# Norm sums by token quarters, one modulation pair inside a norm, moved stores and loads

### What does this kernel compute?

```python
def _rmsnorm(x, g):
    xf = x.astype(jnp.float32)
    xf = xf * lax.rsqrt(jnp.mean(xf * xf, axis=-1, keepdims=True) + EPS)
    return xf.astype(x.dtype) * g
...
    for l in range(DEPTH):
        mod = (c_act @ p["w_ada"][l] + p["b_ada"][l])[:, None, :]
        shift_m, scale_m, gate_m, shift_f, scale_f, gate_f = jnp.split(mod, 6, axis=-1)
        h = _rmsnorm(x, p["g_norm_mix"][l]) * (1 + scale_m) + shift_m
...
        x = x + gate_m * m
        h = _rmsnorm(x, p["g_norm_ffn"][l]) * (1 + scale_f) + shift_f
        if l % 2 == 0:
            f = _swiglu(h, p["w_ffn_in"][l // 2], p["w_ffn_out"][l // 2])
        else:
            f = _moe_swiglu(h, p["w_router"][l // 2], p["b_router"][l // 2],
                            p["w_exp_in"][l // 2], p["w_exp_out"][l // 2])
        x = x + gate_f * f
    y = _rmsnorm(x, p["g_final"])
```

### What does the change do?

The sums of the norms and of the LayerNorms are made by four matmuls for a block, one for each quarter of 80 tokens, into bands of 32 rows; root and reciprocal work on 128x80, and four matmuls with a column of the identity spread the result over all rows in PSUM, which VectorE reads. Pair 10 of layer 0 has its weights in a scratch tile and its products around the dense layer's norm. The gate columns' stores go behind the tenth expert load, the caches' loads behind two more weight loads. The late rows are asked for after chunk 9 and not 12, the last expert chunk is ordered by output half, and the sample rows' residual is added by VectorE and not by TensorE.

```diff
-ADA_AT_FFN = {1: (0, 10), 4: (0, 11), 7: (1, 0), 10: (1, 1), 13: (1, 2), 16: (1, 3), 19: (1, 4), 21: (1, 5)}
+ADA_AT_NORM = (0, 10)
+LATE_AT = (5120, 2560)
+ADA_AT_FFN = {4: (0, 11), 7: (1, 0), 10: (1, 1), 13: (1, 2), 16: (1, 3), 19: (1, 4), 21: (1, 5)}
...
+        x_s = y_late[0:TS, 2, :]
+        late = (y_late[:, 0, :], y_late[:, 1, :], more[:, 2, D:2 * D])
...
+            if (l, k // 2) == ADA_AT_NORM:
+                buf = wide_flat[:, LATE_AT[k % 2]:LATE_AT[k % 2] + SLOT]
...
+        sum_q = py[:, 0:TQ]
+        rstd_rows = py[:, P:P + T]
...
-                        if l and j == 8:
-                            sp.wait_ge(mods_added, DEPTH * ADA_PAIRS)
-                            for s_ in range(2):
-                                for c in range(DC):
-                                    sp.dma_start(gate_dram[s_, c * P:(c + 1) * P].unsqueeze(1),
-                                                 mods[:, l, 40 + c, s_:s_ + 1]).then_inc(gate_stored, 16)
-                    if s == 1 and l == 0:
+                    if s == 3 and l == 0:
                         cache_loads()
...
+                def late_loads(h):
+                    m = ADA_AT_NORM[1]
+                    for dst, src in halves(ada_rows(l, 2 * m + h),
+                                           w3["ada"][l][:, 4 * h:4 * h + 4, ADA_COLS * m:ADA_COLS * (m + 1)], 4):
+                        sp.dma_start(dst, src).then_inc(late_full[h], 16)
+
                 for j in range(4):
                     n = ring_no["out", l, j]
                     load(n, cols(n, w3["out"][l], 2 * P * j))
+                    if l == ADA_AT_NORM[0] and j == 1:
+                        sp.wait_ge(tmp_free, tmp_before["short", l] + 4)
+                        late_loads(0)
                 if l % 2 == 0:
+                    sp.wait_ge(merged_ready, 4 * (l + 1))
+                    late_loads(1)
...
+                        if k == MSLOTS - 1:
+                            sp.wait_ge(mods_added, DEPTH * ADA_PAIRS)
+                            for i in range(2):
+                                for c in range(DC):
+                                    sp.dma_start(gate_dram[i, c * P:(c + 1) * P].unsqueeze(1),
+                                                 mods[:, l, 5 * DC + c, i:i + 1]).then_inc(gate_stored, 16)
...
-            for c, (dst, landed) in enumerate(((x_tok, early_rows), (y_late, late_rows))):
+            early = [x_tok[:, t, :] for t in range(3)]
+            for c, (dst, landed) in enumerate(((early, early_rows), (late, late_rows))):
                 if c == 1:
-                    pool.wait_ge(chunk_done, last * CPP + (ring_no["moe", 1, 0] + 12))
+                    pool.wait_ge(chunk_done, last * CPP + (ring_no["moe", 1, 0] + 9))
                     nc.gpsimd.sem_inc(late_asked, 1)
                 for t in range(3):
                     at = bass.IndirectOffsetOnAxis(ap=pos_i[0:rows[t], c, t:t + 1], axis=0)
-                    nc.gpsimd.indirect_dma_start(dst[0:rows[t], t, :], None, rows_dram[:, :], at).then_inc(landed, 16)
+                    nc.gpsimd.indirect_dma_start(dst[t][0:rows[t], :], None, rows_dram[:, :], at).then_inc(landed, 16)
...
+            def late_part(l, m, rs):
+
+                sums = ada_sums(l, m)
+                for r in rs:
+                    if r == 0:
+                        pe.wait_ge(mods_added, ADA_PAIRS * l + m)
+                    if r % 4 == 0:
+                        pe.wait_ge(late_full[r // 4], 32)
+                    v = ada_rows(l, 2 * m + r // 4)
+                    for b in range(4):
+                        ins = nc.tensor.matmul(sums[32 * b:32 * b + 32, :], c32[:, r, :],
+                                               v[:, r % 4, P * b:P * (b + 1)], start=(r == 0), stop=(r == 7))
+                if rs[-1] == 7:
+                    ins.then_inc(late_done, 1)
...
+            def quarter_sums(squares, is_first, is_last):
+
+                for g in range(4):
+                    ins = nc.tensor.matmul(sum_q[32 * g:32 * g + 32, :], ones[:, 0:32], squares[:, TQ * g:TQ * g + TQ],
+                                           start=is_first, stop=is_last)
+                return ins
+
+            def spread():
+
+                for g in range(4):
+                    ins = nc.tensor.matmul(rstd_rows[:, TQ * g:TQ * g + TQ],
+                                           ident[:, 32 * g:32 * g + 1].broadcast_to([P, P]), rstd_q[:],
+                                           start=True, stop=True)
+                return ins
+
             def norm_sums(k, blocks=range(DC)):
 
                 for c in blocks:
                     if c % 2 == 0:
                         pe.wait_ge(sq_ready, DC // 2 * k + c // 2 + 1)
-                    ins = nc.tensor.matmul(py[:, 0:T], ones[:], sq(k)[:, c, :], start=(c == 0), stop=(c == DC - 1))
+                    ins = quarter_sums(sq(k)[:, c, :], c == 0, c == DC - 1)
                 if c == DC - 1:
                     ins.then_inc(sum_ready, 1)
+
+            def norm_spread(k):
+                pe.wait_ge(rstd_ready, k + 1)
+                spread().then_inc(rstd_spread, 1)
...
                         pe.wait_ge(ln_sq, l + 1)
-                        group(py[:, 0:T], [(ones[:], hT[:, BC + c, :]) for c in range(BC)]).then_inc(ln_ss, 1)
+                        for c in range(BC):
+                            ins = quarter_sums(hT[:, BC + c, :], c == 0, c == BC - 1)
+                        ins.then_inc(ln_ss, 1)
+                    if j == 2:
+                        pe.wait_ge(ln_rstd, l + 1)
+                        spread().then_inc(ln_spread, 1)
...
+                if l % 2 == 0:
+                    pe.wait_ge(xc_ready, l + 1)
+                    late_part(*ADA_AT_NORM, (0, 1))
                 norm_sums(2 * l + 1, (DC - 2, DC - 1))
                 if l % 2 == 0:
+                    late_part(*ADA_AT_NORM, (2, 3))
+                norm_spread(2 * l + 1)
+                if l % 2 == 0:
+                    late_part(*ADA_AT_NORM, range(4, 8))
                     def split_weights(k, rows, width):
...
+                        if k == 0:
+                            ada_turn(*ADA_AT_NORM)
...
+                    pe.wait_ge(x_ready, DC // 2 * (2 * l + 2))
+                    for c in range(DC):
+                        ins = nc.tensor.transpose(lg[0:TS, c * P:(c + 1) * P], xT[:, c, TP:T], ident[:])
+                    ins.then_inc(xs_tr, 1)
...
-                            for f in range(f0, f1):
-                                if f % 4 == 0:
+                            order = [(f, h) for f in range(f0, f1) for h in range(2)]
+                            if f1 == EC and is_last_pass:
+                                order.sort(key=lambda fh: fh[1])
+                            for f, h in order:
+                                if f % 4 == 0 and h == 0:
                                     pe.wait_ge(hidT_split, p * 3 + (f // 4 + 1))
-                                for h in range(2):
-                                    c = slice(h * 512, (h + 1) * 512)
-                                    ins = three(mmp[:, 2 + h, :], hidT_hi[:, f, :], hidT_lo[:, f, :],
-                                                hi[:, f - f0, c], lo[:, f - f0, c], f == 0, f == EC - 1)
+                                c = slice(h * 512, (h + 1) * 512)
+                                ins = three(mmp[:, 2 + h, :], hidT_hi[:, f, :], hidT_lo[:, f, :],
+                                            hi[:, f - f0, c], lo[:, f - f0, c], f == 0, f == EC - 1)
+                                if f1 == EC and is_last_pass and (f, h) == (EC - 1, 0):
+                                    ins.then_inc(y_half, 1)
...
-                            nc.tensor.matmul(z_banks(t)[0:rows[t], c], SzT[:, t * P:t * P + rows[t]],
-                                             y_gated[t // 2][:, c], start=True, stop=False)
-                            for c in range(4 * h, 4 * h + 4):
+                            ins = nc.tensor.matmul(z_banks(t)[0:rows[t], c], SzT[:, t * P:t * P + rows[t]],
+                                                   y_gated[t // 2][:, c], start=True, stop=(t == 2))
+                            for c in range(4 * h, 4 * h + 4) if t < 2 else ():
...
-                nc.scalar.activation(std[:], py[:, 0:T], ACT.Sqrt, scale=1.0 / D,
+                nc.scalar.activation(std_q[:], sum_q, ACT.Sqrt, scale=1.0 / D,
...
+                    act.wait_ge(xs_tr, 1)
+                    copy(x_s, lg[0:TS, :]).then_inc(xs_copied, 1)
...
-                link(V.reciprocal(rstd[:], std[:]))
+                V.reciprocal(rstd_q[:], std_q[:]).then_inc(rstd_ready, 1)
+                dve.wait_ge(rstd_spread, k + 1)
...
-                        V.tensor_tensor(hT[:, c, :], xT[:, c, :], rstd[:], ALU.mult).then_inc(xn_step, 1)
+                        V.tensor_tensor(hT[:, c, :], xT[:, c, :], rstd_rows, ALU.mult).then_inc(xn_step, 1)
...
+                        if t == 2:
```

(57 more changed lines are left out.)

### Where does the old version spend its time?

One profiled execution on the slowest core, in us unless ns is written; L12 is line 12 of the kernel. 1 busy time (PEld: TensorE's weight loads), 2 busy tenths in 40 slices (PEclk: granted clock), 3 DMA queues, 4 the chain that ended last, 5 costly groups with the idle time before them and its releaser, 6 DMA issues.

```text
span 1461.7 us, 24398 instructions
## 1 busy us (share of the span) xinstructions
PE 1400.5 (96%) x9311; PEld 1233.2 (84%) x9311; DVE 1021.5 (70%) x1393; ACT 784.1 (54%) x1066; POOL 43.5 (3%) x66
## 2 busy tenths in 40 slices
PE   6999999999799999998999999998899999999996
PEld 5888999877799999996989998777488888888885
DVE  2486999776544444425769987754788988898886
ACT  2534448634443333225444476343677887788763
POOL 0010100000000000000001000000200000000020
PEclk8999999999899999999999999999799999999999
DMA  9965744225647786434767763245689999999993
GB/s 323 235 196 180 245 135 120 69 79 167 173 145 221 212 249 239 162 102 124 219 192 262 217 140 122 72 146 172 224 301 386 386 379 384 377 386 384 375 381 108
DMA packets 282690, 328.39 MB, mean 225 GB/s; under 512 B 34654, under 2 KB 192806, under 8 KB 282598
## 3 DMA queue, kind: packets, MB, share of 16 engines
q1 hardware_dynamic: 276146, 317.18, 65.9%
q0 software_dynamic: 1472, 5.24, 1.0%
q10 hardware_dynamic: 4980, 4.69, 0.9%
HBM read 312.41 MB, written 14.66 MB: 224 GB/s over the span
## 4 chain that ended last, share of the span: by engine, by line
PE 86%; DVE 4%; DMA 4%; SPq 3%; ACT 2%; issue 1%; POOLq 0%; POOL 0%; DVEq 0%; ACTq 0%
PE mmp L858 14%; PE mmp L860 14%; PE mmp L859 14%; PE mmp L852 8%; PE mmp L1272 7%; PE mmp L1274 7%; PE mmp L1273 7%; PE px L917 2%; PE py L828 2%; DMA ring<-in_w_ada_dram 1%; SPq L709 1%; PE py L933 1%; PE lg L1034 1%; DMA ring<-in_w_exp_in_dram 1%; DMA ring<-in_w_in_dram 1%
## 5 line engine op out<-in xcount | busy, mean ns | idle before, releaser
L858 PE MATMUL mmp<-hT_hi,wm_hi 128*128 128x320 f32 (+1 forms) x976 | 308.6, 316 | 4.2 <-issue 4.0
L860 PE MATMUL mmp<-hT_hi,ring_lo 128*128 128x320 f32 (+1 forms) x976 | 306.1, 314 | 0.0
L859 PE MATMUL mmp<-hT_lo,wm_hi 128*128 128x320 f32 (+1 forms) x848 | 264.6, 312 | 0.0
L1891 DVE TENSOR_TENSOR ring_lo<-ring,wm_hi 128x1024 fp32r<-128x1024 f32 (+1 forms) x124 | 148.2, 1201 | 80.1 <-ACT wm_hi L1470 77.9
L858 PEld LDWEIGHTS mmp<-hT_hi,wm_hi 128*128 128x128 f32 (+1 forms) x976 | 184.8, 189 | 8.8 <-issue 6.4
L860 PEld LDWEIGHTS mmp<-hT_hi,ring_lo 128*128 128x128 f32 (+1 forms) x976 | 184.3, 189 | 0.2
L1470 ACT CAST wm_hi<-ring 128x1024 fp32r<-128x1024 f32 (+1 forms) x124 | 126.8, 1030 | 91.1 <-PE mmp L860 74.8
L859 PEld LDWEIGHTS mmp<-hT_lo,wm_hi 128*128 128x128 f32 (+1 forms) x848 | 160.4, 189 | 0.2
L1427 ACT ACTIVATE tmp<-mmp 128x320 f32<-128x320 f32 x70 | 30.6, 437 | 211.2 <-PE mmp L860 159.0
L1979 DVE SCALAR_TENSOR_TENSOR conv<-u_conf,dwc,conv 128x350 f32<-128x350 f32 x240 | 132.2, 581 | 3.0
L2113 DVE TENSOR_TENSOR wd_lo<-ring,wd_hi 128x2048 fp32r<-128x2048 f32 (+1 forms) x34 | 75.7, 2230 | 63.6 <-ACT wd_hi L1635 63.4
(11 more groups left out here) (389 smaller groups left out, 2860.1 us busy)
## 6 DMA issues: line engine op xcount, KB each, us to landing
ring<-in_w_in_dram SPq DMA_DIRECT2D x104, 512.0 KB, 4.8
ring<-in_w_exp_in_dram SPq DMA_DIRECT2D x64, 512.0 KB, 7.8
more<-in_w_exp_in_dram SPq DMA_DIRECT2D x64, 512.0 KB, 11.3
ring<-in_w_ada_dram SPq DMA_DIRECT2D x56, 512.0 KB, 7.2
more<-in_w_exp_out_dram SPq DMA_DIRECT2D x48, 512.0 KB, 6.4
ring<-in_w_ffn_in_dram SPq DMA_DIRECT2D x44, 512.0 KB, 6.0
wide<-in_w_ada_dram SPq DMA_DIRECT2D x40, 512.0 KB, 7.5
ring<-in_w_branch_dram SPq DMA_DIRECT2D x48, 256.0 KB, 2.9
```

The source lines that it names most:

```text
L858: nc.tensor.matmul(out, w_hi, x_hi, start=is_first, stop=False)
L859: nc.tensor.matmul(out, w_hi, x_lo, start=False, stop=False)
L860: return nc.tensor.matmul(out, w_lo, x_hi, start=False, stop=is_last)
L1891: V.tensor_tensor(mix_rows(ring_lo, l, s, r), mix_rows(ring, l, s, r), mix_hi(l, s, r).bitcast(F32), ALU.subtract).then_inc(mix_lo_ready, 1)
```

### How fast was the old version?

| | |
|---|---|
| time, median of 3 | 1461.11 us (1460.54 to 1461.16) |
| the profiled execution's own time | 1463.48 us |
| its span | 1461.7 us |
| PE busy | 1400.5 us (96%) |
| DVE busy | 1021.5 us (70%) |
| ACT busy | 784.1 us (54%) |
| DMA, mean | 225 GB/s |
| mean granted clock | 0.978 of full speed |

### What happened to the run time?

Run time stayed within half a per cent, down by 0.38%.

The changed kernel takes 1457.41 us (median of 13 executions, 1446.25 to 1459.33), the kernel before 1462.13 us beside it (13 executions, 1460.45 to 1466.64). The ratio is 0.9962, 95% interval 0.9948 to 0.9976: faster, clear of the noise, by some 5.6 us or 0.4%, where 15 us were forecast.

A forecast was written before the change was run, and what follows sets the result against it. TensorE, busy for 96% of the span, was taken to bound the kernel; terms 3.2 + 4.1 + 0.9 + 2.0 + 4.8 + 1.0 = 16.0 us, less a little for new waits, gave 1446 us, 8 times in 10 between 1441 and 1453.

The forecast's parts named there:

- the spread of the norms' result over all rows: At the norms: the spread and its two hand-overs give back about 0.9 us of what sums, reciprocal and root win.
- the end: End of the kernel: late rows asked for three chunks earlier remove TensorE's wait and the slow products behind it, about 4.8 us.
- The dense norm: Norm before the dense layer: 1.2 us won in its last sums and 1.0 us behind them.
- Moving pair 10 out of the product stream: Dense layer: pair 10's 1.88 us leave the product stream for the norm's gap.
- Layer 1's first norm: Start of layer 1: shorter sums, reciprocal and root, less the spread, gain 3.2 us.
- The MoE norm: Norm ahead of the experts: gains 1.9 us, less about 1.0 for a copy of the sample rows: 0.9 us.
- The copy of the sample rows: At the MoE norm: costs about 1.0 us on ScalarE ahead of the first expert weights.
- their transfer is over, so TensorE's wait goes: End: the late rows' 8.59 us transfer finishes before the last product, so TensorE's 3.13 us wait goes.
- The LayerNorms: Convolution LayerNorms: each loses 1.0 of TensorE's 2.15 us, 2.0 us in all.
- Start and gate stores: First norm beside weight loads, and caches or gate columns TensorE hardly waits for: together 1.0 us.
- The strongest way to the other side: Moved transfers too late, caches or pair 10's second half holding TensorE some 18 us: 1464 us; slower given 0.03.
- the spread's result, read from PSUM: At the norms: the PSUM operand may slow VectorE's eight products, eating a little of the gain.

### Why was the prediction wrong: 15 us forecast, 5.6 measured?

**The main cause.** The change took about 10 us out of the kernel at full clock and not 15, and up to 4 of the 10 went back to the lower clock. Over 13 executions the changed kernel's span times its mean granted clock is 1419.4 us, against 1429 to 1430 us for 44 executions of the kernel before; the time lost to the lower clock level (span times 1 minus clock) is 34.8 us, against 31. This count halves waiting time at the lower level too, which a faster clock would not shorten. In two traces of the changed kernel TensorE was busy in 33.2 of 44.2 us and in 66.4 of 81.8 us at the lower level, so an estimate from these is nearer 9 us won and 3 given back. The quartered norms bring that loss: put alone into the kernel before, they win 6.6 us at full clock and lose 34.5 us to the clock where the kernel before beside them lost 30.5. Of the forecast's terms two failed most: the spread of the norms' result over all rows took 1.1 to 2.0 us at each of the three later norms, where 0.9 was reckoned with its hand-overs, and the end won 0.7 to 2.1 us and not 4.8.

**The clock was not in the sum.** The prediction reckoned TensorE's gaps at the norms by their chains and left out how fast TensorE runs behind them. TensorE's rows fall from a granted clock of 1.00 to 0.50 around its waits, and products behind the dense norm then take 0.27 us and not 0.15. How much of that falls on products differs between executions of one program: two traces of the changed kernel with the same waits have 33.2 (the first) and 66.4 us (the second) of products at the lower level, and spans of 1444.3 and 1458.5 us. Over its 13 executions span and lost time go together (correlation 0.88; a microsecond lost costs 0.7 us of span). The Trainium skill, page "TensorE: Matmul & The Clock Gate", section "Part 1: The HAM clock gate", states that the number of slow products at the start of a kernel varies from run to run; these two traces show the same around waits all through the kernel. The profiled execution, at 1446.25 us, met the forecast of 1446 only by its clock of 0.985; twelve others lay between 1449.68 and 1459.33 us.

**The dense norm was to win 2.2 us in its gap and won 0.1.** From the out projection's last product to the dense layer's first it took 11.08 us before and 10.95 after. The reciprocal did shrink from 2.17 to 0.66 us. But the spread took back more than its price, and the term left out the load of the root's table, which stood under the long sums before. ScalarE's timeline of the kernel before:

```profile
392.22 0.74 ACT L1392 ACTIVATE wide<-xT 128x640 f32<-128x640 f32 x1 [1.61 <-DVEq L2130]
392.97 1.28 ACT L1396 ACT_TABLE_LOAD   x1
395.22 0.53 ACT L1396 ACTIVATE std<-py,eps 128x320 f32<-128x320 f32 x1 [0.97 <-PE py L933]
```

and of the changed kernel:

```profile
389.44 0.74 ACT L1489 ACTIVATE wide<-xT 128x640 f32<-128x640 f32 x1 [2.08 <-DVEq L2232]
390.19 1.28 ACT L1493 ACT_TABLE_LOAD   x1
391.48 0.33 ACT L1493 ACTIVATE std_q<-py,eps 128x80 f32<-128x80 f32 x1
```

Before, the root waited 0.97 us for the sums after its table was there; now the sums take 0.76 us, end at 390.98 us, and the root waits 0.50 us more for the table. The load's 1.28 us agree with the 1283 ns that the Trainium skill states on its page "ScalarE: Activation LUTs", section "What ACT_TABLE_LOAD costs". The spread was reckoned at 0.9 us with its hand-overs and took 2.01 us of the chain by itself, at the lower clock: the largest part, over 1 us, of the 2.1 us that are missing. And the last residual blocks come from VectorE, 2.8 us after TensorE's last out product and not 2.3 as before, so TensorE's earlier end was not passed on whole. The 11.08 us themselves hold slow sums (2.19 us for two blocks): in another trace with the old norm, of the kernel with its gate stores alone moved, the same gap is 10.25 us, so the new norm may have won nothing there. Moving pair 10 out of the product stream, reckoned at 1.9 us, won about that: the dense layer's stream is 4.1 and 3.1 us shorter in the two traces, but products at the lower level fill 6.1 us of it before and none and 4.0 after, which by half of the difference makes 3.1 and 1.1 us of it clock.

**Layer 1's first norm was to win 3.2 us.** From the dense layer's last product to layer 1's first it won 1.7 us in the first trace and 0.8 in the second, and in the second 1.2 us were lost again before the first scores, where more products run at the lower clock. The missing part is the same: the root begins when its table is there, 0.8 us behind the end of the sums, and the spread with its hand-overs takes 1.2 us in the first trace and 2.1 in the second, where 0.9 was reckoned.

**The MoE norm was to win 0.9 us and lost 0.2 to the router's first product, and 0.8 to 1.8 us more to the first expert product.** The copy of the sample rows stands on ScalarE's chain for 0.89 us, as forecast; the missing part is again the table (the root begins 0.5 us behind the sums) and the spread of 2.0 us. Behind the router TensorE's waits grew by 1.6 to 2.2 us.

**The end was to win 4.8 us and won 0.7 to 2.1.** The late rows were indeed asked for earlier, 24 us ahead of the last expert product's end and not 15, and had landed 13 us ahead of it. But the step "their transfer is over, so TensorE's wait goes" failed. VectorE does the gating of those rows behind its last weight split, and it began that 3.3 us before the end of the last product, against 3.0 before. TensorE's wait was 3.13 us and is 2.67. Before, the last split was done early and VectorE stood idle for the transfer:

```profile
1430.56 2.28 DVE L2184 TENSOR_TENSOR more_lo<-more,we_hi_b 128x2048 fp32r<-128x2048 f32 x1
1434.85 1.28 DVE L2309 SCALAR_TENSOR_TENSOR y_late<-y_late,small,tok 128x1024 f32<-128x1024 f32 x1 [2.01 <-DMA y_late<-rows_dram,pos_i]
```

Now the last split itself ends later, 3.2 us before the last product's end and not 5.0, because ScalarE's casts ahead of it wait for the last weights, as its timeline in the changed kernel shows:

```profile
1409.80 1.91 ACT L1791 CAST we_hi_a<-more 128x2048 fp32r<-128x2048 f32 x1 [3.02 <-DMA more<-in_w_exp_out_dram]
1412.50 1.90 ACT L1791 CAST we_hi_b<-more 128x2048 fp32r<-128x2048 f32 x1 [0.79 <-DMA more<-in_w_exp_out_dram]
...
1415.17 1.91 ACT L1791 CAST we_hi_b<-more 128x2048 fp32r<-128x2048 f32 x1 [0.39 <-DMA more<-in_w_exp_out_dram]
```

In the kernel before these three casts wait for no transfer. The late rows are now on their way at the same time as the last weights: the last weight load takes 14.2 to 14.8 us from issue to landing in the four traces with the late rows asked for after chunk 9, and 10.2 to 11.1 us in the four with chunk 12, though all eight issue it 21 to 22 us ahead of the last product's end. That the one transfer slows the other is the likely reading; the earlier request was not run alone. What the prediction had right is that the products behind the wait run faster when the clock holds: 1.10 us for the first two in the first trace, against 1.80 before. In the second trace they took 1.75 us, so this part was luck. The two sizes that the prediction names, a wait of 3.13 us and 1.80 against 0.86 us, add up to 4.1 us and not to 4.8.

**The LayerNorms were to win 1.0 us each; their sums and spread take 1.77 us together where the sums took 2.15.** Six blocks' sums of the dense and of the MoE norm that stand inside the out projections, which the prediction left out, are shorter too, and each mixer stage won 1.3 us, in layer 1 against the 297.8 us that it took in other traces with the old sums.

**Start and gate stores were put at 1.0 us together.** The start follows the clock: 1.9 us shorter in one trace and 3.9 longer in the other, at a mean granted clock of 0.93 and 0.85 over the first 92 us, against 0.91 before. At the gate stores both traces show 3.5 us less than the trace of before. With those stores moved alone, though, the kernel took 1461.51 us against 1462.11 (ratio 0.9998, 0.9984 to 1.0012), and two other traces with the stores at their old place lack the 3.5 us: they were a delay of the one profiled execution, and moving the stores won nothing that can be measured.

**The strongest way to the other side**, late transfers holding TensorE up for 18 us, did not occur: TensorE has no new wait for a transfer above 0.2 us in either trace. Nor did the spread's result, read from PSUM, slow VectorE's eight products, 0.48 us each against 0.49.

What stays open: why shorter norms leave more products at the lower clock, and not only other ones, was not isolated further. With the very first norm alone put back the clock stayed as low (0.975), so the later norms carry it; which of them does was not tried. A root whose table is loaded earlier was not tried either, nor the late rows' request or the LayerNorms alone.

### What carries over to other kernels?

Before shortening one link of a chain through several engines, list what its length was hiding: here a 1.28 us table load stood under the sums, and VectorE's last weight split stood close behind a transfer. When a transfer is moved earlier, look at what it then shares its time with. Price a wait of TensorE together with the granted clock of the products behind it, and read the clock of every timed execution and not of the profiled one alone, whose luck was worth 11 us. A difference between two single traces, like the 3.5 us at the gate stores, is looked for in a third before it gets a cause. A change worth under one per cent of a kernel with many short waits is judged by medians of many executions; span times clock beside them says whether work or clock moved.

### What did the runs show of the hardware?

- One program with the same waits ran in 1444.3 and in 1458.5 us, with 33.2 and 66.4 us of products at the lower clock level.
- Four bands of 32 output rows are summed in full precision 3.5 times as fast as all 128 rows at once: 32 matmuls of 80 columns with their weight loads took 1.29 us at the first norm, against 4.57 us for eight of 320 columns.
- With the transfer of the late rows on its way, the last expert weight load took 14.2 to 14.8 us from issue to landing in four traces; in four traces without it 10.2 to 11.1 us.
- Keeping TensorE busy raised the clock to 0.99 but cost 6.6 us at one norm, since filler products of 0.23 us run in order ahead of the sums.
